# First norm's channel factors: on the turned input instead of on each weight tile

**Profiler page.** How to read it: one execution, slowest core, us unless ns; L and a number is a source line. 1 busy time by engine, 2 the same in 40 slices (tenths; PEclk the granted TensorE clock), 3 DMA queues, 4 the chain that set the end, 5 groups by cost and what they waited for, 6 DMA issues and landing times.

```text
span 1758.8 us, 31148 instructions
## 1 busy us (share of the span) xinstructions
PE 1726.5 (98%) x12335; PEld 1658.5 (94%) x12335; DVE 1208.8 (69%) x1881; ACT 642.9 (37%) x1231; POOL 678.6 (39%) x473
## 2 busy tenths in 40 slices
PE   8999999999998999999999999999999999999997
PEld 8999999888888889989999999999999999999997
DVE  5888563566664567553574688877777777798685
ACT  6210013555551222250012445444444444534343
POOL 4654334334356667422333224544455554000000
PEclk9999999999999999999999999999999999999999
DMA  8634728675735554456545332222222221998252
GB/s 280 201 121 133 232 101 253 172 186 151 185 94 156 129 124 93 98 184 240 188 146 171 99 92 74 74 75 74 74 74 74 79 86 58 371 340 273 90 194 89
DMA packets 246755, 260.69 MB, mean 148 GB/s; under 512 B 50161, under 2 KB 198365, under 8 KB 246162
## 3 DMA queue, kind: packets, MB, share of 16 engines
q1 hardware_dynamic: 232482, 227.49, 43.2%
q10 hardware_dynamic: 14128, 31.21, 5.0%
HBM read 178.09 MB, written 76.09 MB: 145 GB/s over the span
## 4 chain that ended last, share of the span: by engine, by line
PE 53%; DVE 6%; POOL 3%; DMA 3%; ACT 1%; issue 1%; SPq 0%; ACTq 0%; DVEq 0%; POOLq 0%
PE bank L156 50%; DMA down_raw<-in_w_down 1%; DMA gate<-gate_scratch 1%; DVE merged L2301 1%; PE bank L2018 1%; PE bank L1975 1%; POOL w_lo L872 1%; POOL w_raw L868 1%; DVE prod L2294 1%; POOL ssm_wt L1712 1%; POOL ssm_w L1715 1%; POOL ssm_w L1710 0%; PE bank L2003 0%; POOL w_hi L870 0%; DVE xt L3130 0%
## 5 line engine op out<-in xcount | busy, mean ns | idle before, releaser
L156 PE MATMUL bank<-act_hi,w_hi 128*128 128x364 f32 (+1 forms) x1296 | 435.8, 336 | 5.9 <-POOL w_lo L872 1.6
L156 PE MATMUL bank<-act_lo,w_hi 128*128 128x364 f32 (+1 forms) x1296 | 425.6, 328 | 0.0
L156 PE MATMUL bank<-act_hi,w_lo 128*128 128x364 f32 (+1 forms) x1296 | 425.4, 328 | 0.0
L156 PEld LDWEIGHTS bank<-act_hi,w_hi 128*128 128x128 f32 x1296 | 243.7, 188 | 16.4 <-issue 6.3
L156 PE MATMUL bank<-x_forms,up_forms 128*128 128x272 f32 x1824 | 254.9, 289 | 1.0 <-DVE up_raw L3198 0.8
L156 PEld LDWEIGHTS bank<-act_lo,w_hi 128*128 128x128 f32 x1296 | 243.7, 188 | 0.1
L156 PEld LDWEIGHTS bank<-act_hi,w_lo 128*128 128x128 f32 x1296 | 243.2, 188 | 0.0
L156 PEld LDWEIGHTS bank<-x_forms,up_forms 128*128 128x128 f32 x1824 | 239.1, 188 | 1.7 <-DVE up_forms L3192 1.0
L156 PE MATMUL bank<-act_form,down_form 128*128 128x272 f32 x1848 | 233.4, 288 | 1.8 <-DVE y_t L3316 1.2
L156 PEld LDWEIGHTS bank<-act_form,down_form 128*128 128x128 f32 x1848 | 231.6, 188 | 2.7 <-DVE y_t L3316 1.7
L2676 POOL TENSOR_TENSOR up_forms<-up_w_raw,up_forms 128x512 fp32r<-128x512 f32 x60 | 89.1, 1485 | 185.7 <-ACT up_forms L2929 185.7
(11 more groups left out here) (392 smaller groups left out, 2957.6 us busy)
## 6 DMA issues: line engine op xcount, KB each, us to landing
down_raw<-in_w_down SPq DMA_DIRECT2D x121, 256.0 KB, 4.5
w_raw<-in_w_in SPq DMA_DIRECT2D x44, 512.0 KB, 4.8
up_w_raw<-in_w_up SPq DMA_DIRECT2D x44, 512.0 KB, 4.7
gate<-gate_scratch ACTq DMA_DIRECT2D x24, 544.0 KB, 4.0
act_scratch<-ffn_act SPq DMA_DIRECT2D x22, 544.0 KB, 4.8
act_raw<-act_scratch SPq DMA_DIRECT2D x44, 272.0 KB, 4.8
gate_scratch<-gate_out ACTq DMA_DIRECT2D x48, 182.0 KB, 2.5
w_raw<-in_w_out SPq DMA_DIRECT2D x14, 512.0 KB, 4.3
```

The lines of the kernel that those rows point to most:

```text
L156: mm = pe.matmul(out, w(k), x(k)[:, c0:c0 + cn], start=first and k == ks[0] and n == 0, stop=last and k == ks[-1] and n == 2, skip_group_c ...
```

**Old kernel.**

- median of three runs: 1763.65 us (1763.05 to 1763.67)
- the profiled execution: 1760.58 us, its span 1758.8 us
- TensorE busy: 1726.5 us (98%)
- VectorE busy: 1208.8 us (69%)
- GpSimd busy: 678.6 us (39%)
- ScalarE busy: 642.9 us (37%)
- TensorE's granted clock: 0.999

**Task.**

```python
def rmsnorm(x, g):
    y = x * lax.rsqrt(jnp.mean(x * x, axis=-1, keepdims=True) + EPS)
    return y * g
...
h = rmsnorm(x, norm_mix_g[l])          # x: 1024 + 64 frames of 1024 channels
z = h @ w_in[l]
u_pool, u_ssm = z[..., 0:512], z[..., 512:1024]
q, k, v = ...                          # 512 columns each
logf = log_sigmoid(z[..., 2560:2568] + b_f)
gates = sigmoid(z[..., 2568:])         # 3 * 1024 columns
```

**Modification.** The turned tile is multiplied by the channel factors on VectorE, out of PSUM, one half of the channels after the other, into one of two buffers in SBUF. ScalarE makes the whole high part of a tile from that buffer, one token tile later in its order, and VectorE the whole low part. GpSimd's multiplication of each weight tile, and VectorE's of the eight forget columns, are taken out.

```diff
@@ vector (entry)
+            def x_low(j):
+                cols = slice(TOK[j][0], TOK[j][0] + TOK[j][1])
+                dve.wait_ge(x_hi, j + 1)
+                dve.tensor_tensor(m.hl[:, :, cols], xg(j), m.hh[:, :, cols].bitcast(F32), ALU.subtract
+                                  ).then_inc(x_lo, 1)
             for j, (c0, cn) in enumerate(TOK):
                 x, cols = by_k[home[j]], slice(c0, c0 + cn)
+                gain = m.gain1[:].unsqueeze(2).to_broadcast([P, KD, cn])
+                dve.wait_ge(x_turned, j + 1)
+                if j > 1:
+                    dve.wait_ge(x_lo, j - 1)
+                dve.tensor_tensor(xg(j)[:, half_b], x[:, half_b, 0:cn], gain[:, half_b], ALU.mult).then_inc(x_gain, 1)
                 dve.wait_ge(x_out_a, j + 1)
-                dve.tensor_copy(m.hh[:, half_a, cols], x[:, half_a, 0:cn]).then_inc(x_hi, 1)
-                dve.wait_ge(x_hi, j + 1)
-                dve.tensor_tensor(m.hl[:, half_a, cols], x[:, half_a, 0:cn], m.hh[:, half_a, cols].bitcast(F32), ALU.subtract)
-                dve.wait_ge(x_out, j + 1)
-                dve.tensor_tensor(m.hl[:, half_b, cols], x[:, half_b, 0:cn], m.hh[:, half_b, cols].bitcast(F32), ALU.subtract
-                                  ).then_inc(x_lo, 1)
+                dve.tensor_tensor(xg(j)[:, half_a], x[:, half_a, 0:cn], gain[:, half_a], ALU.mult).then_inc(x_gain, 1)
+                if j:
+                    x_low(j - 1)
+            x_low(8)
+            dve.wait_ge(x_lo, 9)
@@ scalar (entry)
+            def x_high(j):
+                cols = slice(TOK[j][0], TOK[j][0] + TOK[j][1])
+                act.wait_ge(x_gain, 2 * j + 2)
+                act.activation(m.hh[:, :, cols], xg(j), ACT.Copy).then_inc(x_hi, 1)
             for j, (c0, cn) in enumerate(TOK):
                 act.wait_ge(x_turned, j + 1)
                 act.activation(xr[:, half_a, cols], x[:, half_a, 0:cn], ACT.Copy).then_inc(x_out_a, 1)
-                act.activation(m.hh[:, half_b, cols], x[:, half_b, 0:cn], ACT.Copy)
+                act.wait_ge(x_gain, 2 * j + 1)
                 act.activation(xr[:, half_b, cols], x[:, half_b, 0:cn], ACT.Copy).then_inc(x_out, 1)
+                if j:
+                    x_high(j - 1)
                 if j in (4, 5):
                     square(j - 4)
+            x_high(8)
@@ tensor (entry)
                 if j > 2:
-                    pe.wait_ge(x_lo, before + 1)
+                    pe.wait_ge(x_gain, 2 * before + 2)
                     pe.wait_ge(x_out, before + 1)
@@ gpsimd (entry; the gate tiles likewise)
-            pool.wait_ge(g_out, 1)
                 pool.wait_ge(w_ld[a], 16 * (t // 2) + 16)
                 if t == 1:
                     pool.wait_ge(x_lo, 6)
-                pool.tensor_tensor(m.raw[:, a], m.raw[:, a], gain, ALU.mult).then_inc(w_scaled, 1)
...
+        gained = (dve_sq, z[:, 1, 0:D])
+        xg = lambda j: gained[j % 2].rearrange("p (k c) -> p k c", c=P)[:, :, 0:TOK[j][1]]
```

More of the change, by code:

```diff
@@ L118, in prefetch_blocks, with prefetch_split @@
         eng.dma_start(shape(m.raw[:, a]), src).then_inc(nxt.raw_ld[a], 16)
-def prefetch_split(pool, m, nxt, own=None, own_matmuls=0, gain=None):
+def prefetch_split(pool, m, nxt, own=None, own_matmuls=0):
     pool.sem_inc(nxt.w_split, 2)
@@ L127, in prefetch_split @@
         pool.wait_ge(nxt.raw_ld[a], 16)
-        split_tile(pool, m, nxt, a, a, gain)
+        split_tile(pool, m, nxt, a, a)
 def whole(raw):
@@ L145, in __init__ @@
         self.w_split, self.w_hi, self.mm_done = sem(f"{tag}_w_split"), sem(f"{tag}_w_hi"), sem(f"{tag}_mm_done")
-        self.w_scaled = sem(f"{tag}_w_scaled")
 def three_pass(pe, out, lhs, rhs, cols, first=True, last=True, ks=range(KD), onto=False):
@@ L587, in add_mask, with high @@
                     pool.tensor_tensor(keys, keys, mask[0:TS, 0:TS], ALU.add).then_inc(masked, 1)
-            def scale(t):
+            def high(t):
                 pool.wait_ge(ws.raw_ld[t % 2], 16 * (t // 2) + 16)
-                pool.tensor_tensor(m.raw[:, t % 2], m.raw[:, t % 2], by_channel(m.gain1[:]), ALU.mult).then_inc(ws.w_scaled, 1)
-            def high(t):
-                pool.wait_ge(ws.w_scaled, t + 1)
                 pool.wait_ge(ws.mm_done, t + 1)
@@ L613, in gpsimd @@
             pool.wait_ge(entry.tile_mm, len(TILES))
[L614 to L619, removed]
+            split_tile(pool, m, ws, 1, 1)
+            for n in range(N):
                 if n + 2 < N:
@@ L862, in attention_engines, with split_tile @@
         return (sync, gpsimd, tensor, scalar, vector), first_loads
[L865 to L869, removed]
+def split_tile(pool, m, s, a, n):
     pool.tensor_copy(m.wh[:, a], m.raw[:, a]).then_inc(s.w_hi, 1)
@@ L872, in split_tile @@
     pool.tensor_tensor(m.wl[:, a], m.raw[:, a], m.wh[:, a].bitcast(F32), ALU.subtract).then_inc(s.w_split, 1)
-def by_channel(gain):
-    return gain.unsqueeze(2).to_broadcast([P, KD, P])
 JOBS = [("q", 0), ("q", 1), ("q", 2), ("q", 3), ("k", 0), ("f", 0), ("k", 1), ("k", 2), ("k", 3), ("v", 0), ("v", 1), ("v", 2),
@@ L963, in entry_engines @@
             sem(n) for n in ("x_turned", "x_out", "x_out_a", "x_hi", "x_lo", "vec_done", "vec_out"))
-        w_scaled, w_hi, w_split, tile_mm, f_mm, mix_mm, evac = (
-            sem(n) for n in ("w_scaled", "w_hi", "w_split", "tile_mm", "f_mm", "mix_mm", "evac"))
+        x_gain, w_hi, w_split, tile_mm, f_mm, mix_mm, evac = (
+            sem(n) for n in ("x_gain", "w_hi", "w_split", "tile_mm", "f_mm", "mix_mm", "evac"))
         part_hi, part_lo, z_turned, tok_out = (
             sem(n) for n in ("part_hi", "part_lo", "z_turned", "tok_out"))
-        ck_turned, ck_hi, ck_lo, hist_turned, hist_out, wf_scaled, wf_hi, wf_lo, wp_hi, wp_lo = (
-            sem(n) for n in ("ck_turned", "ck_hi", "ck_lo", "hist_turned", "hist_out", "wf_scaled", "wf_hi",
+        ck_turned, ck_hi, ck_lo, hist_turned, hist_out, wf_hi, wf_lo, wp_hi, wp_lo = (
+            sem(n) for n in ("ck_turned", "ck_hi", "ck_lo", "hist_turned", "hist_out", "wf_hi",
                              "wf_lo", "wp_hi", "wp_lo"))
@@ L1138, in gpsimd @@
             pool.memset(wfhl[:].bitcast(F32), 0.0)
-            pool.wait_ge(g_out, 1)
-            gain = by_channel(m.gain1[:])
             for t in range(len(TILES)):
@@ L1150, in gpsimd @@
                     pool.wait_ge(tile_mm, t - 1)
-                pool.wait_ge(w_scaled, t + 1)
                 pool.tensor_copy(m.wh[:, a], m.raw[:, a]).then_inc(w_hi, 1)
@@ L1157, in gpsimd @@
             pool.wait_ge(tile_mm, len(TILES) - 1)
-            split_tile(pool, m, m.gate_ws, 0, 0, gain)
+            split_tile(pool, m, m.gate_ws, 0, 0)
         def tensor(pe):
@@ L1359, in scalar @@
             high(("q", 1))
-            act.wait_ge(wf_scaled, 1)
+            act.wait_ge(wf_ld, 16)
             act.activation(wfh, wf[:], ACT.Copy).then_inc(wf_hi, 1)
@@ L1417, in vector @@
             dve.tensor_copy(m.gain1[:], acc[0][:, 0, 0:KD]).then_inc(g_out, 1)
+            dve.wait_ge(g_out, 1)
+            def x_low(j):
[3 more added lines that the diff above has]
+                                  ).then_inc(x_lo, 1)
             for j, (c0, cn) in enumerate(TOK):
                 x, cols = by_k[home[j]], slice(c0, c0 + cn)
-                dve.wait_ge(x_out_a, j + 1)
-                dve.tensor_copy(m.hh[:, half_a, cols], x[:, half_a, 0:cn]).then_inc(x_hi, 1)
-                dve.wait_ge(x_hi, j + 1)
-                dve.tensor_tensor(m.hl[:, half_a, cols], x[:, half_a, 0:cn], m.hh[:, half_a, cols].bitcast(F32), ALU.subtract)
-                dve.wait_ge(x_out, j + 1)
-                dve.tensor_tensor(m.hl[:, half_b, cols], x[:, half_b, 0:cn], m.hh[:, half_b, cols].bitcast(F32), ALU.subtract
-                                  ).then_inc(x_lo, 1)
+                gain = m.gain1[:].unsqueeze(2).to_broadcast([P, KD, cn])
[3 more added lines that the diff above has]
+                dve.tensor_tensor(xg(j)[:, half_b], x[:, half_b, 0:cn], gain[:, half_b], ALU.mult).then_inc(x_gain, 1)
+                dve.wait_ge(x_out_a, j + 1)
+                dve.tensor_tensor(xg(j)[:, half_a], x[:, half_a, 0:cn], gain[:, half_a], ALU.mult).then_inc(x_gain, 1)
[3 more added lines that the diff above has]
+            dve.wait_ge(x_lo, 9)
             for j in range(6, 9):
@@ L1549, in vector @@
             dve.wait_ge(wf_ld, 16)
-            dve.tensor_tensor(wf[:], wf[:], m.gain1[:].unsqueeze(2).to_broadcast([P, KD, HEADS]), ALU.mult).then_inc(wf_scaled, 1)
             slot(2)
@@ L1912, in gate_split @@
                 pool.wait_ge(piece_mm, tiles_done(n - 2 - GATE0))
-            split_tile(pool, m, gws, n % 2, n, gain)
+            split_tile(pool, m, gws, n % 2, n)
         gate_split(12)
```

**Effect.** New time over old: 1.0074, so slower.

The kernel with the change takes 1776.55 us (median of six runs, 1773.36 to 1778.24) against 1763.21 us for the kernel before in the same comparison: a ratio of 1.0074, 95% interval 1.0064 to 1.0085. That is 13.3 us slower. The profiled execution took 1773.36 us, the lowest of the six; its span is 1771.6 us, 12.8 more than before.

A forecast was written before the change was run, and what follows sets the result against it. TensorE, busy throughout 30 to 60 us and fed just in time, was taken to bound the kernel. 1763.65 + 11.6 (entry) + 1 (hand-overs) - 1.2 (freed GpSimd) = 1775.0 us, range 1770.5 to 1781.0.

The forecast's parts named there:

- chain of hand-overs: Entry: multiply 0.69, copy 0.60, high part 1.07, subtract 1.20 us follow one another, 3.56 us a tile, nothing overlapped; before, 2.06.
- The rival: Entry: engines overlap neighbouring tiles, VectorE's 2.6 us sets the pace; ninth low part near 31; 1763 us if attention recovers; no separate chance.
- TensorE is full behind the entry: After the entry: TensorE has no slack there, so nothing gives back the 11.6 us lost.
- the entry loses 11.6 us: Entry: first low part ends near 11.9, eighth near 36.5, ninth near 37.2 against 25.6; TensorE loses 11.6 us.
- hand-overs 1: Entry: hand-overs by semaphore between engines add about 1 us to the loss.
- a TensorE that restarts slowly: Entry: TensorE may restart slowly after its new gaps, making the loss larger; no size given.
- a GpSimd that slows the subtractions: Entry: GpSimd may slow VectorE's subtractions, making the loss larger; no size given.
- the freed GpSimd gives back 1.2 us: Weight tiles: about 1.9 us less GpSimd work in each of 44 gains 1.2 us, most of it in attention.
- The 6.1 us of idle time: Attention stage: TensorE idles for 6.1 us, where most of the 1.2 us gain was placed; the rival recovers it all.

**Why the prediction came out as it did.**

The main cause of the 13.3 us is the entry: the low parts of the nine token tiles (the input less its rounded high part) come later, and the first product's third group of frames, which needs all nine, starts 15.6 us late (at 41.30 us against 25.67). The largest part of this that a run took away by itself is a ring of waits. VectorE's multiplication of a half, ScalarE's copy of it, ScalarE's high part of the tile before and VectorE's subtraction follow one another, at 3.63 us a token tile where VectorE's three operations took 2.06. With ScalarE's order alone changed, so that the high part comes before the copy, the same instructions run at 2.52 us a tile, the third group starts 5.9 us earlier, and the kernel takes 1769.83 us, 5.5 us less by the ratios to the kernel before. With TensorE also kept busy in its waits, and GpSimd's split of the second weight tile moved behind the ninth low part, the third group starts another 2.6 us earlier and the kernel takes 1766.92 us. The last 7.1 of the 15.6 us remained in every run; they are the late first tile, VectorE's longer work and longer waits.

Point by point:

- That a chain of hand-overs and not the engines' work sets the pace: right. A turn of the ring was forecast at 3.56 us a tile from four durations and measured at 3.63. The rival, that the engines overlap neighbouring tiles so that VectorE's 2.6 us set the pace, is what ScalarE's changed order gives (2.52 us a tile), not what the change as made gives.
- That the loss reaches the end because TensorE is full behind the entry: right. The first eviction of a product is 15.9 us late, and the last one in attention still 15.2. Behind it GpSimd's freed time gives some back: the last merging sum is 12.6 us late.
- That the entry loses 11.6 us, and hand-overs 1: too small by 3.0 against the 15.6 measured. The forecast named a TensorE that restarts slowly and a GpSimd that slows the subtractions as risks, without a place in the sum; both came. TensorE's granted clock is 0.50 after the first gap, so the sixth token tile is turned late: with TensorE kept busy the ninth low part ends 2.3 us earlier. GpSimd's split of the second weight tile falls on a subtraction, which takes 2.31 us instead of 1.23. The same happens to the first subtraction (1.92 us), so that the first low part ends at 12.43 and not at 11.9. And the sum had a slip: 11.9 and seven turns of 3.56 give 36.8 for the eighth low part, not 36.5.
- That the freed GpSimd gives back 1.2 us, most of it in attention: too small, and mostly in the wrong place. With the multiplications put back by ones, the stretch from the first eviction to the last merging sum goes from 893.1 to 896.5 us: 3.3 us are given back. From the last eviction of the first products to the last one in attention, both kernels took 253.5 us. 2.2 us came from the mixing stage, where TensorE had waited twice for GpSimd's low part of a weight tile (1.6 us in all), 0.7 from the first products and 0.4 from merging. The 6.1 us of idle time that the forecast read as attention's were in the main not GpSimd's: TensorE waited 3.0 us for VectorE and 1.5 us on its own sequencer between the stages, as it does after the change. Only 1.2 us were a wait for GpSimd, for a weight tile at the start of the mixing stage, and that one went away.

So 1775.0 lies as near to 1776.55 as it does partly by luck: two terms were each too small and stand with opposite signs, 3.0 us of loss and 2.1 us of gain that the sum did not have. The entry's mechanism was right and its term too small; the step that failed is the give-back, in its size and its place.

On the clock, rows of the kernel after around TensorE's two gaps (the stretch and its length in us, busy time and count of TensorE, its weight loads, VectorE, ScalarE and GpSimd, then TensorE's granted clock, the third number from the end, DMA share and GB/s):

```profile
14.00:20.00 6.00, 0.16 (x1) 0.19 (x2) 3.95 (x5) 3.32 (x5) 0.00 (x0) 0.55 1.05 279
20.00:24.00 4.00, 4.00 (x14) 3.92 (x15) 2.31 (x3) 2.58 (x4) 0.00 (x0) 0.50 0.17 43
...
28.00:32.00 4.00, 1.01 (x10) 0.77 (x8) 2.88 (x4) 3.12 (x6) 0.00 (x0) 0.96 0.00 0
32.00:36.00 4.00, 3.49 (x11) 3.49 (x12) 2.88 (x4) 1.54 (x2) 3.33 (x2) 0.50 0.00 0
```

TensorE was idle for 7.06 us ahead of 19.84 and for 3.49 us ahead of 32.51, and began its next products at 0.50: from 20.28 on one every 0.30 us, where it is one every 0.17 us at 1.00. At the lower clock TensorE worked without a gap up to 41.30, when the third group starts; the ninth low part had ended at 41.24, so the two held that group up together. The Trainium skill, in "TensorE: Matmul & The Clock Gate", Part 1, says that the array runs at 1.2 or at 2.4 GHz according to how busy it has been; the trace agrees, with granted clocks of 0.50 and 1.00.

What stays open: of the 7.1 us that the entry still loses with the order changed, TensorE kept busy and the split moved, no run took the late first low part (3.1 us, 1.2 of it beside GpSimd's first split), VectorE's longer work (2.9 us) and its longer waits (1.1 us) apart; these are worked out from the rows.

**What to carry to other kernels.**

When work is moved between engines, write down for each new operation which operation of the other engine it waits for and which one waits for it, and add up the loop: here VectorE and ScalarE were busy for 62% of the stretch each, and the loop's sum gave the pace to within 0.07 us. Where one engine's order holds an operation that is ready behind one that is not, putting the ready one first is the first thing to try; here that one move was worth 5.5 of the 13.3 us. And 100 us taken off an engine that is ahead gave back 3.3 us: look for the waits that end on it, stage by stage, before counting on its idle time.

**What was not expected of the hardware.**

A subtraction on VectorE with both inputs in SBUF took 1.22 to 1.23 us alone, but 1.63 to 3.42 us over the runs where GpSimd's split of a weight tile ran beside it. The seventh tile's subtraction in the timeline of the kernel after, with GpSimd's split (start us, us, engine, line, what):

```profile
33.71 2.37 POOL L1135 TENSOR_TENSOR w_lo<-w_raw,w_hi 128x1024 fp32r<-128x1024 f32 x1
...
34.86 2.31 DVE L1411 TENSOR_TENSOR act_lo<-half_region,act_hi 128x1024 fp32r<-128x1024 f32 x1 [1.01 <-ACT act_hi L1306]
```

GpSimd's operation ends at 36.08 and VectorE's at 37.17, 1.09 us behind it, nearly its full time alone: it did not share, it stood still. The one of 3.42 us, in the kernel with only ScalarE's order changed, also ended 1.09 us behind the split (32.74 and 31.65), and the one of 1.63 us, with TensorE kept busy, 1.08 us (12.31 and 11.23). The Trainium skill, in "SBUF — State Buffer", section "SBUF: two separate sides", says that GpSimd and a VectorE operation with two SBUF inputs hold one pair of ports in turn, for a whole instruction; the trace agrees, with these 1.09 us. Out of PSUM, VectorE's multiplications of 512 elements took 0.68 or 0.69 us throughout, and so did the kernel before's subtractions beside GpSimd's split (at 23.21 and 23.82, the split from 22.92 to 25.32); so the change also moved the low parts to where GpSimd can hold them up.

The same shows in VectorE's busy time over the whole kernel. It fell from 1208.8 to 1182.0 us, although the entry gave VectorE more to do, and with GpSimd's multiplications put back by ones it was 1216.3 us, with the same 1880 instructions of VectorE. So those multiplications stretch VectorE's operations by 34.3 us in all, while the kernel's time behind the entry changed by 3.3 us: nearly all of it lay off the path.
